# One block product fewer in three of sixteen projection units, weight low parts in place, and an output bias added by DMA

## The chip, the cores and the metric

One core of a Trainium2 chip runs the whole program. The metric is the device time of one execution in microseconds, given as the median over runs; a profiled execution gives the rows.

## What is computed

A decoder trunk of two layers on 256 tokens with D = 2048, all in float32. Layer 0 is an RG-LRU block, layer 1 latent attention over keys and values shared by all its heads; each is followed by a SwiGLU feed-forward (FFN) of width 5632. What matters here are the two output projections, 256 x 2048 by 2048 x 2048, each added to the residual stream h:

```python
def rglru_block(...):
    ...
    return (jax.nn.gelu(gate_br) * rec) @ w_out + b_out

def mla_block(...):
    ...
    return o.reshape(bsz, seq, N_HEADS * V_D) @ w_o

h = h + rglru_block(...)   # layer 0
h = h + mla_block(...)     # layer 1
h = h + swiglu(rmsnorm(h, norm_ffn[layer]), ffn_w_in[layer], ffn_w_out[layer])
```

## The kernel before

**Precision.** Every float32 operand is split into a high part (rounded to fp32r, on ACT: `split`, line 555) and a low part (the difference, on DVE: line 1005). A product is three matmuls of 128x128 by 128x512: high by high, high by low, low by high (`product`, line 1731). PE is fed in this way in all stages.

**Chunks.** Weights come in chunks of 1 MB, a `raw` tile of 4 x 512 columns in a ring of four slots, loaded by SP's DMA queue (`load`, line 362), one DMA per chunk, in program order. ACT writes `w_hi`, DVE the low part. `raw_lo` lies at the same address as `raw`: where the low part is written to `raw_lo` (the FFN stages), a load must wait until PE has used the chunk (`in_place`, semaphore `chunk_used`); where it goes to `w_lo`, a load waits only for DVE (`w_lo_done`).

**A projection** (`project`, `projection_unit`; d = 0 for the LRU, d = 2 for attention) is 16 units of one chunk each, in two halves of eight: half 0 gives columns 0 to 1023 of the result, half 1 the rest. A unit covers two tiles of 128 rows of the weight: 2 x 2 x 2 products, 24 matmuls, into four of the eight PSUM banks. In the last unit of a half banks end one after another, and DVE adds each to h (`results_to_h`, line 1121, four instructions). PE does the transposes of h for the next stage inside units 13 and 14. The activations ("stationary" operands) are split in groups of four tiles, ACT at line 597 and DVE at line 1031. In attention's projection units 0 and 1 are made in two parts (`half_units`), between the last heads' transposes, scores and outputs, which PE, ACT and DVE do at the same time (`pair`).

**The FFN** has an up stage (`up`) and a down stage (`two_pass`, 44 units in two halves). Some of its units are already made with seven products in place of eight (`sum_unit`), by the known scheme for 2 x 2 blocks with sums of blocks. DVE makes sums of the activation's blocks (`down_sums`, line 1083 on) and of the weight's blocks (`sums`, lines 1041 to 1046), ACT and DVE split them (`split_sums`, lines 616 to 625 and 1051 to 1058). Four more banks hold the terms shared by two results; after the last such unit of a half ACT copies one of them (`p1_out`, line 646) and DVE adds them up (`shared_add`, lines 1066 to 1071) and to h (`shared_to_h`, lines 1164 and 1167). The shared banks of one half are the result banks of the other. So in half 1 PE waits, ahead of the first unit with sums, until the four copies of half 0 are done (`h_done`). In the down stage such units are 2, 5, 7, 10, 12, 15 and 17 of each half.

**Order of the work.** Each engine's program is written out by hand. ACT and DVE run four chunks ahead of PE: in iteration n of `project` they first do what belongs to unit n, then split chunk n + 4:

```python
for n in range(KT - 4):
    if n in (1, 3) or n == d == 0:
        g = (n + 3) // 2
        stationary(g, wo_slot(g) if d else act_slot(g), DOWN_G0[d] + g + 1)
    if n == KT // 2 - 1:
        results_to_h(d, 0, KT // 2)
    split((DOWN_C[d] + n + 4) // 4, n % 4)
```

`into_next` then splits the first four chunks of the stage behind, with the activation tiles of that stage (line 565 on ACT, 1010 on DVE) between them.

**The bias** of the LRU's projection: POOL loads it to `bout`, spread over 128 partitions, once the LRU's gated activations are done (line 1646), and adds it to the two row tiles of h (line 1649); DVE waits for that before its first copy to h.

## Time and profile before

| | us |
|---|---|
| median of 3 runs | 1996.56 |
| lowest, highest | 1995.83, 1996.84 |
| the profiled execution, its own time | 1996.43 |
| its span | 1994.6 |
| granted TensorE clock, mean | 1.0 |
| first projection (PE) | 227.5 to 316.3 |
| attention's projection (PE) | 1191.0 to 1289.1 |
| DMA read | 375.08 MB, 189 GB/s |

The span is from the first to the last instruction that the profile records; 1.8 us of the execution's time lie around it. A row of a timeline gives start, duration, engine, line and names; a figure in brackets is the idle time of the engine ahead of it and what ended it. Matmuls are pipelined and their recorded durations overlap, so PE's pace is read from the starts or from a count over a stretch.

### The profile page before, as it was taken

The page shows a single profiled execution, that of the slowest core. Times are in us where ns is not written, and L with a number is a line of the kernel's source. Part 1 is how long each engine was busy: PE and PEld are TensorE (multiplying, and loading weights), DVE is VectorE, ACT ScalarE, POOL GpSimd, SP SyncE. Part 2 cuts the span into 40 slices and gives each one's busy share as a digit, 9 for nine tenths or more (in the row PEclk, how much of TensorE's full clock was granted, in tenths as well). Part 3 has the DMA queues.
Part 4 walks back from the last instruction along what each step waited for, and adds up shares of the span by engine and source line. Part 5 has one row for each costly group of instructions (what it writes and reads, how often), then busy time and mean ns, then how long its engine had stood idle before and what let it go on. Part 6 is the DMA issues. An engine that isn't in the chain of part 4 may idle for free.

```text
span 1994.6 us, 26207 instructions
## 1 busy us (share of the span) xinstructions
PE 1974.2 (99%) x9907; PEld 1683.8 (84%) x9907; DVE 1649.1 (83%) x1849; ACT 1136.6 (57%) x1356; POOL 76.5 (4%) x113
## 2 busy tenths in 40 slices
PE   7999999999999999999999999999999999999999
PEld 7999988888888888888898888888888888888887
DVE  6868655788888889999976886468988898899897
ACT  5478445555555556556676664455555555556564
POOL 1140200000000000000001110000000000000000
PEclk9999999999999999999999999999999999999999
DMA  8564663556556565565565435355656556655554
GB/s 278 170 206 158 206 212 115 199 193 202 197 191 209 191 204 194 195 206 192 209 201 169 127 126 185 111 189 192 205 194 205 194 191 208 193 196 203 200 202 168
DMA packets 159488, 378.21 MB, mean 190 GB/s; under 512 B 6154, under 2 KB 10516, under 8 KB 159028
## 3 DMA queue, kind: packets, MB, share of 16 engines
q1 hardware_dynamic: 158960, 376.02, 56.4%
q0 software_dynamic: 272, 1.13, 0.2%
q8 instruction: 48, 0.79, 0.2%
q14 instruction: 28, 0.23, 0.0%
q10 hardware_dynamic: 180, 0.05, 0.0%
HBM read 375.08 MB, written 2.10 MB: 189 GB/s over the span
## 4 chain that ended last, share of the span: by engine, by line
PE 89%; issue 5%; DVE 2%; ACT 1%; DMA 1%; POOL 1%; POOLq 0%; SPq 0%; DVEq 0%; ACTq 0%
PE bank L1731 75%; PE bank L1912 10%; PE bank L1692 2%; PE bank L1724 1%; PE bank L1715 1%; DVE w_lo L1005 0%; POOL stats L1676 0%; DMA h<-in_x 0%; ACT w_hi L555 0%; DMA raw<-in_ffn_w_in 0%; DMA raw<-in_ffn_w_out 0%; PE bank L1894 0%; ACT gtmp L687 0%; ACT w_hi L618 0%; ACT w_lo L621 0%
## 5 line engine op out<-in xcount | busy, mean ns | idle before, releaser
L1731 PE MATMUL bank<-w_hi,act_hi 128*128 128x512 f32 x1840 | 720.2, 391 | 1.7 <-issue 1.5
L1731 PE MATMUL bank<-w_hi,act_lo 128*128 128x512 f32 x1840 | 716.4, 389 | 0.0
L555 ACT ACTIVATE w_hi<-raw 128x2048 fp32r<-128x2048 f32 (+2 forms) x271 | 509.8, 1884 | 331.6 <-DMA raw<-in_ffn_w_in 149.5
L1731 PE MATMUL bank<-raw_lo,act_hi 128*128 128x512 f32 x1584 | 616.4, 389 | 0.0
L1005 DVE TENSOR_TENSOR raw_lo<-raw,w_hi 128x2048 fp32r<-128x2048 f32 x176 | 401.8, 2288 | 112.6 <-ACT w_hi L555 110.5
L1731 PEld LDWEIGHTS bank<-w_hi,act_hi 128*128 128x128 f32 x1840 | 345.5, 188 | 74.9 <-issue 2.6
L1731 PEld LDWEIGHTS bank<-w_hi,act_lo 128*128 128x128 f32 x1840 | 345.4, 188 | 72.1
L1731 PEld LDWEIGHTS bank<-raw_lo,act_hi 128*128 128x128 f32 x1584 | 297.5, 188 | 60.5
L1005 DVE TENSOR_TENSOR w_lo<-raw,w_hi 128x2048 fp32r<-128x2048 f32 (+2 forms) x95 | 211.8, 2240 | 84.3 <-ACT w_hi L555 84.0
L1055 DVE TENSOR_TENSOR raw_lo<-raw,w_hi 128x2048 fp32r<-128x2048 f32 x88 | 201.0, 2284 | 0.0
L618 ACT ACTIVATE w_hi<-raw 128x1024 fp32r<-128x1024 f32 x88 | 93.0, 1057 | 130.0 <-DMA raw<-in_ffn_w_in 107.9
L1731 PE MATMUL bank<-w_lo,act_hi 128*128 128x512 f32 x432 | 153.9, 389 | 0.0
L1731 PE MATMUL bank<-w_lo 128*128 128x512 f32 x528 | 148.2, 389 | 0.0
L1912 PE MATMUL bank<-act_hi,w_hi 128*128 128x256 f32 x512 | 145.6, 284 | 0.0
L1912 PE MATMUL bank<-act_lo,w_hi 128*128 128x256 f32 x512 | 145.1, 283 | 0.0
L1912 PE MATMUL bank<-act_hi,w_lo 128*128 128x256 f32 x512 | 145.1, 283 | 0.0
L1731 PE MATMUL bank<-w_hi,w_lo 128*128 128x512 f32 x352 | 122.7, 389 | 0.0
L1731 PEld LDWEIGHTS bank<-w_lo 128*128 128x128 f32 x528 | 99.1, 188 | 20.6
L621 ACT ACTIVATE w_lo<-t_raw 128x1024 fp32r<-128x1024 f32 x88 | 92.5, 1051 | 35.7 <-DVE t_raw L1042 35.7
L1051 DVE TENSOR_TENSOR w_lo<-t_raw,w_lo 128x1024 fp32r<-128x1024 f32 x88 | 107.4, 1220 | 0.0
L1912 PEld LDWEIGHTS bank<-act_hi,w_hi 128*128 128x128 f32 x512 | 98.6, 193 | 0.1
L1912 PEld LDWEIGHTS bank<-act_lo,w_hi 128*128 128x128 f32 x512 | 98.6, 192 | 0.0
(230 smaller groups left out, 2440.5 us busy)
## 6 DMA issues: line engine op xcount, KB each, us to landing
raw<-in_ffn_w_in SPq DMA_DIRECT2D x176, 1024.0 KB, 5.3
raw<-in_ffn_w_out SPq DMA_DIRECT2D x88, 1024.0 KB, 4.9
raw<-in_lru_w_in SPq DMA_DIRECT2D x32, 1024.0 KB, 5.4
raw<-in_lru_w_out SPq DMA_DIRECT2D x16, 1024.0 KB, 5.4
raw<-in_w_o SPq DMA_DIRECT2D x16, 1024.0 KB, 5.0
raw<-in_w_ukv SPq DMA_DIRECT2D x8, 1024.0 KB, 5.4
raw<-in_w_uq SPq DMA_DIRECT2D x8, 768.0 KB, 4.5
raw<-in_w_dkv SPq DMA_DIRECT2D x8, 576.0 KB, 4.3
```

Of the source, the lines that this page charges most:

```text
L555: A.activation(flat_chunk(w_hi, s, size), flat_chunk(raw, s, size), ACT.Copy).then_inc(w_hi_done, 1)
L618: A.activation(w_hi[s][:, first, :], raw[s][:, first, :], ACT.Copy)
L621: A.activation(sum_hi_tiles(e)[:, 0:2, :], sum_tiles(t_raw, e)[:, 0:2, :], ACT.Copy).then_inc(sum_hi, 1)
L1005: V.tensor_tensor(flat_chunk(to, s, size), flat_chunk(raw, s, size), flat_chunk(w_hi, s, size).bitcast(F32), ALU.subtract).then_inc(w_lo_d ...
L1051: V.tensor_tensor(sum_tiles(w_lo_t, e)[:, 0:2, :], sum_tiles(t_raw, e)[:, 0:2, :], sum_hi_tiles(e)[:, 0:2, :].bitcast(F32), ALU.subtract)
L1055: V.tensor_tensor(flat_chunk(raw_lo, s, KC * W), flat_chunk(raw, s, KC * W), flat_chunk(w_hi, s, KC * W).bitcast(F32), ALU.subtract)
L1692: i = T.matmul(outs[t], x_part, wp, start=first and n == 0, stop=last and n == 2)
L1715: i = T.transpose(hT_psum(d, b, q)[:, t * P:(t + 1) * P], h[:, t, k * P:(k + 1) * P], ident[:, :])
L1724: i = T.transpose(banks[q // 2][:, (q % 2) * SEQ + t * P:(q % 2) * SEQ + (t + 1) * P], gtmp[:, t, q * P:(q + 1) * P], ident[:, :])
L1731: i = T.matmul(bank[:, :], x_part, w_part, start=first and n == 0, stop=last and n == 2)
L1912: i = T.matmul(lru_bank(idx, q), w_part, x_part, start=first and kk == kks[0] and n == 0, stop=last and kk == kks[-1] and n == 2)
```

## The change

- In each projection units 4, 9 and 11 (`PROJ_SUMS`: unit 4 of half 0, units 1 and 3 of half 1) are made with sums: 21 matmuls each. DVE makes the sums of activation and weight blocks for them, ACT and DVE split them, and after units 4 and 11 the shared terms are added up and to h, as in the down stage. In half 1 PE waits for the four copies of half 0 ahead of unit 9; the transposes in unit 13 wait for the shared banks of half 1 to be read (`u_done`).
- In both projections the low parts are written to `raw_lo`. The loads of the projections from their fifth chunk on, and the first four of the up stage, wait for `chunk_used`.
- `bout` and POOL's additions are gone. POOL issues two DMAs, one for each row tile, that read the bias row for 128 partitions and add it to h; DVE waits for them before its first write to h.
- The rest of the diff renumbers semaphores' values and moves `shared_to_h`, `p1_out` and the activation sums into functions that both stages call.

```diff
@@ -87,8 +87,14 @@
 DOWN_SUMS = (2, 5, 7, 10, 12, 15, 17)
 
 UP_TILES, DOWN_TILES = (0, 1, 2, 3), (0, 2, 1, 3)
-SUM_BLOCKS = S_BLOCKS + 2
-SUMS = len(S_UNITS) * S_BLOCKS + 2 * len(DOWN_SUMS)
+
+PROJ_SUMS = ((4,), (1, 3))
+PROJ_ALL = len(PROJ_SUMS[0]) + len(PROJ_SUMS[1])
+
+SUM_BLOCKS = 2 + S_BLOCKS + 2
+A_SUMS = PROJ_ALL + 2 * len(DOWN_SUMS)
+SUMS = len(S_UNITS) * S_BLOCKS + A_SUMS
+U_DONE = FB + 4
 
 
...
@@ -387,7 +391,7 @@
                          raw[u % 4].rearrange("p (f k) n -> p f k n", f=2), in_place)
 
                 for u in range(8):
-                    unit(0, u, slice(0, W), u >= 4)
+                    unit(0, u, slice(0, W), True)
                 with sp_.Fori(1, FB) as i:
                     for u in range(8):
                         unit(i, u, bass.ds(i * W, W), True)
...
@@ -398,7 +402,7 @@
                     half, v = divmod(n, units)
                     v = (v + turn * half) % units
                     load((c0 + n) // 4, n % 4, by_pass[:, half, 2 * v:2 * v + 2, :],
-                         raw[n % 4].rearrange("p (k f) n -> p k (f n)", k=2), in_place)
+                         raw[n % 4].rearrange("p (k f) n -> p k (f n)", k=2), in_place or n >= 4)
 
             two_pass(a["lru_w_out"][0], C_LOUT, KT // 2, False)
...
+
+        def proj_sum_no(n):
+
+
+            half, v = divmod(n, KT // 2)
+            return len(PROJ_SUMS[0]) * half + PROJ_SUMS[half].index(v) if v in PROJ_SUMS[half] else None
 
         def banks_of(odd):
 
@@ -530,6 +540,10 @@
 
             banks = banks_of((half + d) % 2 == 1)[0]
             return banks if d % 2 else [banks[n] for n in (0, 2, 1, 3)]
+
+        def shared_banks(d, half):
+
+            return banks_of((half + d) % 2 == 1)[1]
 
         def sum_tiles(t, e):
 
...
                 else:
                     split((DOWN_C[2 * f + 1] + n) // 4, n % 4)
+
+            def p1_out(d, half, n):
+
+                act.wait_ge(chunk_used, DOWN_C[d] + n + 1)
+                act.wait_ge(h_shared, 2 * d + half)
+                A.activation(gtmp[:, 0, :], shared_banks(d, half)[0][:, :], ACT.Copy).then_inc(p1_done, 1)
+
+            def proj_split(d, n):
+
+                m, s, no = (DOWN_C[d] + n) // 4, n % 4, proj_sum_no(n)
+                if no is None:
+                    split(m, s)
+                else:
+                    split_sums(m, s, SUMS * (d // 2) + no, no % 2, DOWN_TILES, A_SUMS * (d // 2) + no, no % 3)
 
             def two_pass(f):
                 d = 2 * f + 1
                 c0 = DOWN_C[d]
-
-                def p1_out(n, half):
-
-                    act.wait_ge(chunk_used, c0 + n + 1)
-                    act.wait_ge(h_shared, 2 * f + half)
-                    A.activation(gtmp[:, 0, :], banks_of(half == 0)[1][0][:, :], ACT.Copy).then_inc(p1_done, 1)
 
                 for n in range(DOWN_UNITS - 4):
                     half, v = divmod(n, PASS_UNITS)
                     if n == 0:
                         gT_out(FB - 1, FB * (f + 1), ps[0:2])
                     if v == DOWN_SUMS[-1]:
-                        p1_out(n, half)
+                        p1_out(d, half, n)
                     if n % 2:
                         stationary(d, (n + 3) // 2, act_slot((n + 3) // 2))
                     if half == 1 and v == 1 and d < 3:
...
@@ -676,10 +697,13 @@
                     if n in (1, 3) or n == d == 0:
                         g = (n + 3) // 2
                         stationary(d, g, wo_slot(g) if d else act_slot(g))
+                    half, v = divmod(n, KT // 2)
+                    if v == PROJ_SUMS[half][-1]:
+                        p1_out(d, half, n)
                     if n == KT // 2 + 1:
                         squares(d, 0)
                         squares(d, 1)
-                    split((DOWN_C[d] + n + 4) // 4, n % 4)
+                    proj_split(d, n + 4)
                 into_next(d, DOWN_C[d] + KT)
 
             def up(f, c0, d):
...
@@ -996,10 +1020,13 @@
         def _(dve):
             V = nc.vector
 
-            def split(m, s, of_pair=False, to=w_lo):
+            def split(m, s, of_pair=False, to=None):
 
                 if isinstance(m, int) and 4 * m + s >= CHUNKS:
                     return
+                if to is None:
+                    n = 4 * m + s if isinstance(m, int) else 0
+                    to = raw_lo if C_LOUT <= n < C_DKV or n >= C_WO else w_lo
                 size = chunk_size(4 * m + s if isinstance(m, int) else s + (C_PAIR if of_pair else 0))
                 dve.wait_ge(w_hi_done, 4 * m + s + 1)
                 V.tensor_tensor(flat_chunk(to, s, size), flat_chunk(raw, s, size),
...
@@ -1087,6 +1110,40 @@
                                        op0=ALU.mult, op1=ALU.subtract).then_inc(g_sum_step, 1)
                 dve.wait_ge(g_sum_step, 2 * o + 2)
                 V.tensor_tensor(s_raw[:, j, 3, :], a12, s_raw[:, j, 1, :], ALU.add).then_inc(g_sum, 1)
+
+            def activation_sums_lo(o, j):
+
+                dve.wait_ge(g_sum_hi, o + 1)
+                V.tensor_tensor(s_lo[:, j, :, :], s_raw[:, j, :, :], s_hi[:, j, :, :].bitcast(F32),
+                                ALU.subtract).then_inc(g_sum_lo, 1)
+
+            def proj_sums(d, n):
+
+                no, half, v = proj_sum_no(n), n // (KT // 2), n % (KT // 2)
+                m, s = (DOWN_C[d] + n) // 4, n % 4
+                k0 = 2 * ((v + KT // 4 * half) % (KT // 2)) if d else 2 * v
+                source_ready(dve, d, k0 // 4)
+                dve.wait_ge(chunk_used, 4 * m + s - 3)
+                activation_sums(k0, A_SUMS * (d // 2) + no, no % 3)
+                sums(m, s, SUMS * (d // 2) + no, no % 2, DOWN_TILES)
+
+            def proj_split(d, n):
+
+                m, s, no = (DOWN_C[d] + n) // 4, n % 4, proj_sum_no(n)
+                if no is None:
+                    split(m, s)
+                else:
+                    activation_sums_lo(A_SUMS * (d // 2) + no, no % 3)
+                    split_sums(m, s, SUMS * (d // 2) + no, no % 2)
+
+            def down_sums(f, n):
+
+                d, g_no = 2 * f + 1, down_sum_no(n)
+                v, o, j = n % PASS_UNITS, A_SUMS * f + PROJ_ALL + g_no, g_no % 3
+                m, s = (DOWN_C[d] + n) // 4, n % 4
+                dve.wait_ge(gT_act, FB * f + v // 2 + 1)
+                dve.wait_ge(chunk_used, 4 * m + s - 3)
+                activation_sums(2 * v, o, j)
                 sums(m, s, down_unit_no(f, n), g_no % 2, DOWN_TILES)
 
             def down_split(f, n):
...
@@ -1107,10 +1161,7 @@
             def results_to_h(d, half, units):
 
                 result = pass_banks(d, half)
-                if d % 2:
-                    dve.wait_ge(h_shared, d + half)
-                elif d == 0 and half == 0:
-                    dve.wait_ge(bout_added, 1)
+                dve.wait_ge(h_shared, 2 * d + half + 1)
                 for b in (0, 1):
                     for t in range(NT):
                         if b + t < 2:
@@ -1141,38 +1192,48 @@
                         act_tiles(d, 2)
                     split((c_next + n) // 4, n, to=w_lo if d == 1 else raw_lo)
 
+            def shared_to_h(d, half):
+
+                f = d // 2
+                before = S_BLOCKS + 2 if d % 2 else 0
+                shared_add(shared_banks(d, half), SUM_BLOCKS * f + before + half,
+                           U_DONE * f + (FB + 2 if d % 2 else 0) + half)
+                if d == half == 0:
+                    dve.wait_ge(bout_added, 16 * NT)
+                for t in range(NT):
+                    hb = h[:, t, (2 * half) * W:(2 * half + 1) * W]
+                    V.tensor_tensor(hb, hb, gtmp[:, t, :], ALU.add)
+                for t in range(NT):
+                    hb = h[:, t, (2 * half + 1) * W:(2 * half + 2) * W]
+                    i = V.tensor_tensor(hb, hb, mix[:, t, :], ALU.subtract)
+                i.then_inc(h_shared, 1)
+
             def project(d):
                 for n in range(KT - 4):
+                    half, v = divmod(n, KT // 2)
+                    if v == PROJ_SUMS[half][-1]:
+                        if half:
+                            dve.wait_ge(h_sq, NB * d + 2)
+                        shared_to_h(d, half)
                     if n in (1, 3) or n == d == 0:
                         g = (n + 3) // 2
                         stationary(g, wo_slot(g) if d else act_slot(g), DOWN_G0[d] + g + 1)
                     if n == KT // 2 - 1:
                         results_to_h(d, 0, KT // 2)
-                    split((DOWN_C[d] + n + 4) // 4, n % 4)
+                    if proj_sum_no(n + 4) is not None:
+                        proj_sums(d, n + 4)
+                    proj_split(d, n + 4)
                 into_next(d, DOWN_C[d] + KT, KT // 2)
 
...
                 d = 2 * f + 1
-
-                def shared_to_h(half):
-
-                    n = 4 * f + 2 * half
-                    shared_add(banks_of(half == 0)[1], SUM_BLOCKS * f + S_BLOCKS + half,
-                               (FB + 2) * f + FB + half)
-                    for t in range(NT):
-                        hb = h[:, t, (2 * half) * W:(2 * half + 1) * W]
-                        V.tensor_tensor(hb, hb, gtmp[:, t, :], ALU.add)
-                    for t in range(NT):
-                        hb = h[:, t, (2 * half + 1) * W:(2 * half + 2) * W]
-                        i = V.tensor_tensor(hb, hb, mix[:, t, :], ALU.subtract)
-                    i.then_inc(h_shared, 1)
...
@@ -1642,12 +1703,10 @@
                 pool.wait_ge(act_hi_done, HI0["lru"] + 16 + 4 * (n + 1))
                 G.tensor_tensor(feat[:, 2 * n:2 * n + 2, :], feat[:, 2 * n:2 * n + 2, :],
                                 gate_in[n % 4], ALU.mult).then_inc(ix_done, 1)
-            pool.wait_ge(y_done, 4)
-            pool.dma_start(bout[:, :], a["lru_b_out"][0:1, :].broadcast_to([P, D])).then_inc(bout_in, 16)
-            pool.wait_ge(bout_in, 16)
             for t in range(NT):
-                i = G.tensor_tensor(h[:, t, :], h[:, t, :], bout[:, :], ALU.add)
-            i.then_inc(bout_added, 1)
+
+                pool.dma_start(h[:, t, :], a["lru_b_out"][0:1, :].broadcast_to([P, D]),
+                               accum_op=ALU.add).then_inc(bout_added, 16)
             for d in (0, 1):
                 pool.wait_ge(ms_done, d + 1)
                 rstd(SS_T, RS + 2 * (d + 1), 2, D, rstd_done)
...
@@ -1821,21 +1880,34 @@
                     pe.wait_ge(st_lo, DOWN_G0[d] + v // 2 + 1)
                 if d == 0 and v == 0:
                     pe.wait_ge(act_hi_done, HI0[0] - 4 * (1 - half))
-                elif d == 2 and n == KT // 2:
-                    pe.wait_ge(s_max, 2 * PAIRS)
-                    pe.wait_ge(o_done, PAIRS)
+                elif n == PROJ_SUMS[0][0]:
+                    if d:
+                        pe.wait_ge(s_max, 2 * PAIRS)
+                        pe.wait_ge(o_done, PAIRS)
+                    else:
+                        pe.wait_ge(act_hi_done, HI0[0])
+                if v == 0 and half:
+                    pe.wait_ge(u_done, U_DONE * (d // 2) + 1)
                 pe.wait_ge(w_lo_done, DOWN_C[d] + n + 1)
-                if v == KT // 2 - 1:
-                    i = last_unit(s, k0, result, w_lo)
+                no = proj_sum_no(n)
+                if no is not None:
+                    pe.wait_ge(g_sum_lo, A_SUMS * (d // 2) + no + 1)
+                    if n == KT // 2 + PROJ_SUMS[1][0]:
+                        pe.wait_ge(h_done, NB * d + 2)
+                    i = sum_unit(s, no % 2, no % 3, k0, result, shared_banks(d, half), v == PROJ_SUMS[half][0],
+                                 v == PROJ_SUMS[half][-1], tiles=DOWN_TILES)
+                elif v == KT // 2 - 1:
+                    i = last_unit(s, k0, result, raw_lo)
                 elif between or half and v in (5, 6):
-                    plain_unit(s, k0, result, False, False, (0,), DOWN_TILES, w_lo)
+                    plain_unit(s, k0, result, False, False, (0,), DOWN_TILES, raw_lo)
                     if between:
                         between()
                     else:
+                        pe.wait_ge(u_done, U_DONE * (d // 2) + 2)
                         transpose_h(d, v - 5)
-                    i = plain_unit(s, k0, result, False, False, (1,), DOWN_TILES, w_lo)
+                    i = plain_unit(s, k0, result, False, False, (1,), DOWN_TILES, raw_lo)
                 else:
-                    i = plain_unit(s, k0, result, v == 0, False, tiles=DOWN_TILES, lo=w_lo)
+                    i = plain_unit(s, k0, result, v == 0, False, tiles=DOWN_TILES, lo=raw_lo)
                 i.then_inc(chunk_used, 1)
 
             def project(d, n0=0):
```

## Rows read from the trace of the kernel before

**Rows 1.** The page: busy us (share of span) and instructions by engine

```profile
PE 1974.2 (99%) x9907; PEld 1683.8 (84%) x9907; DVE 1649.1 (83%) x1849; ACT 1136.6 (57%) x1356; POOL 76.5 (4%) x113
```

**Rows 2.** The chain that ended last, in order of time: start us, us, what

```profile
39.54 72.20 PE bank L1912 x600
...
227.62 73.47 PE bank L1731 x324
...
1214.02 59.89 PE bank L1731 x264
```

**Rows 3.** PE's waits: engine line, releaser: us in total, times, longest

```profile
PE bank L1731 <- issue: 1.5, 2, 0.7
```

**Rows 4.** Timeline (start us, us, what) of PE, ACT, SP behind LRU's unit 0

```profile
232.92 0.39 PE L1731 MATMUL bank<-w_hi,act_hi 128*128 128x512 f32 x1
...
233.18 1.92 ACT L555 ACTIVATE w_hi<-raw 128x2048 fp32r<-128x2048 f32 x1 [1.20 <-PE bank L1731]
...
233.38 4.44 SPq L362 DMA_DIRECT2D raw<-in_lru_w_out  x2
```

**Rows 5.** DMA issues: KB each, median us from issue to landing

```profile
raw<-in_lru_w_out SPq DMA_DIRECT2D x16, 1024.0 KB, 5.4
raw<-in_w_o SPq DMA_DIRECT2D x16, 1024.0 KB, 5.0
...
bout<-in_lru_b_out POOLq DMA_DIRECT2D x1, 1024.0 KB, 5.0
```

**Rows 6.** Timeline of DVE, FFN down stage: sums, low parts, copies to h

```profile
902.67 0.28 DVE L1083 TENSOR_TENSOR t_raw<-feat_all 128x128 f32<-128x128 f32 x1
...
906.86 1.23 DVE L1051 TENSOR_TENSOR w_lo<-t_raw,w_lo 128x1024 fp32r<-128x1024 f32 x1
...
910.81 1.22 DVE L1031 TENSOR_TENSOR act_lo<-feat_all,act_hi 128x1024 fp32r<-128x1024 f32 x1
911.94 2.47 DVE L1121 TENSOR_TENSOR h<-h,bank 128x512 f32<-128x512 f32 x4
914.34 4.48 DVE L1005 TENSOR_TENSOR raw_lo<-raw,w_hi 128x2048 fp32r<-128x2048 f32 x2
```

**Rows 7.** Timeline of DVE, same stage: shared terms, first instruction and the next

```profile
886.15 0.68 DVE L1066 TENSOR_TENSOR utmp<-gtmp,bank 128x512 f32<-128x512 f32 x1
...
891.32 1.22 DVE L1031 TENSOR_TENSOR act_lo<-feat_all,act_hi 128x1024 fp32r<-128x1024 f32 x1
```

**Rows 8.** Timeline of PE: the second half's first sum unit, same stage

```profile
914.57 0.47 PE L1731 MATMUL bank<-w_hi,act_hi 128*128 128x512 f32 x1
```

**Rows 9.** Timeline of PE: attention's projection, unit 0's second half and unit 4

```profile
1203.57 0.48 PE L1731 MATMUL bank<-w_hi,act_hi 128*128 128x512 f32 x1
...
1222.06 0.39 PE L1731 MATMUL bank<-w_hi,act_hi 128*128 128x512 f32 x1
```

**Rows 10.** Timeline of ACT: two steps of a sum unit; last head's output

```profile
903.78 0.63 ACT L616 ACTIVATE w_lo<-t_raw 128x512 fp32r<-128x512 f32 x1 [3.35 <-PE bank L1731]
...
905.79 1.04 ACT L621 ACTIVATE w_lo<-t_raw 128x1024 fp32r<-128x1024 f32 x1
...
1214.06 0.60 ACT L970 ACTIVATE feat_all<-bank 128x512 f32<-128x512 f32 x1 [3.58 <-PE bank L2039]
```

**Rows 11.** Timeline of POOL, DVE: the bias, and the low part beside it

```profile
235.88 11.61 POOL L1649 TENSOR_TENSOR h<-h,bout 128x2048 f32<-128x2048 f32 x2 [4.52 <-DMA bout<-in_lru_b_out]
...
237.34 5.65 DVE L1031 TENSOR_TENSOR act_lo<-feat_all,act_hi 128x1024 fp32r<-128x1024 f32 x1
```

**Rows 12.** Timeline of DVE: four low parts at the entry of up

```profile
310.01 1.66 DVE L1010 SCALAR_TENSOR_TENSOR act_lo<-bank,cols,act_hi 128x256 fp32r<-128x256 f32 x4 [0.98 <-ACT feat_all L570]
```

**Rows 13.** Timeline of PE: its first work, and matmuls of 256 columns

```profile
12.22 3.79 PE L1894 MATMUL bank<-diag,h 128*128 128x128 f32 x16 [2.28 <-DVE diag L1311]
...
16.45 0.41 PE L1912 MATMUL bank<-act_hi,w_hi 128*128 128x256 f32 x1
16.66 0.41 PE L1912 MATMUL bank<-act_lo,w_hi 128*128 128x256 f32 x1
```

51 lines of the change are left out of this document (20 added, 31 removed).

## The prediction, made before the changed kernel was run

> **What bounds the kernel now.** I read the page first [rows 1]: PE is busy 99% of the span, DVE 83%, ACT 57%, POOL 4%. The chain of waits comes next [rows 2]: in the first projection it is PE for 73.47 us without a break, 324 matmuls of 128x512, and in the attention's for 59.89 us, 264 matmuls. Both give 0.2268 us from one matmul to the next; a plain unit of 24 is 5.44 us. The list of PE's waits [rows 3] has no projection in it: line 1731, which holds every projection and FFN matmul, waited 1.5 us in two waits, 0.7 us the longest. So the time is a count of matmuls, and what a change saves there is kept only while the chunks, and the banks, are ready when PE comes to them. The other engines I followed on the timelines.
>
> **Fewer matmuls.** A unit with sums has 7 products of 3 matmuls in place of 8, so 21 for 24. Three units in each of two projections: 6 x 3 x 0.2268 = **4.08 us less**. This is sure, and it is PE's own path.
>
> **Loads that start later.** Before, low parts went to another buffer and a load waited only for DVE's subtraction. Now they overwrite the raw weights, and the load of chunk n waits until PE has used chunk n-4. I call T(n) the start of the matmul behind unit n. T(0) is 232.92; ACT, waiting for the same unit, starts at 233.18 and SP issues a load at 233.38 [rows 4], so 0.46 us after T. Landing takes 5.4 us (LRU) or 5.0 us (w_o) [rows 5]. With 1.92 us on ACT [rows 4] and 2.29 us on DVE, a plain chunk is ready at T(n-4) + 10.1, and needed at T(n-1), 16.3 us after T(n-4). For that alone the cost is nothing: the three units between cover it, with 6 us left. Without that cover each late microsecond would be PE's.
>
> **DVE's added work.** It now has, per projection, three times the 8.14 us of a unit with sums where a plain chunk costs 2.2 us: 902.67 to 910.81 [rows 6]. Twice it has the shared terms, 886.15 to 891.32, 5.17 us [rows 7]. A plain unit asks 2.29 us of DVE in 5.44 us of PE, so the total fits; the order does not. The second half uses the first half's result banks as its shared banks, so PE waits, ahead of unit 9, for the four result copies. In DVE's program these stand behind the shared terms (after unit 4), chunk 8, the sums and split of chunk 9, and chunk 10. The FFN has two plain units between the halves' border and its first sum, and no chunk is split between those sums and the copies; here it is one unit, with chunk 10 in between.
>
> First projection: T(3) = 232.92 + 3 x 5.44 = 249.2. Chunk 7 is issued at 249.7, lands at 255.1, DVE is done with it at 259.4. Then 5.2 (shared), 2.2 (chunk 8), 8.1 (chunk 9), 2.2 (chunk 10, two in 4.48) and 2.4 us (the copies, 911.94 to 914.34) [rows 6], none of which waits for a load, end at 279.5; PE would go on at 279.7. It wants to at T(8) = 249.2 + 4.76 + 4 x 5.44 = 275.8. **A wait of 3.9 us**; 3.5 if the load lands in 5.0. I take 3.7. The FFN shows that such a handover has nothing to spare even with one unit more of cover: the copies end at 914.4 [rows 6] and PE starts the sum unit that wants them at 914.57 [rows 8].
>
> After that wait everything behind it is later by the same amount. Chunk 11 (sums 279.5 to 287.6) is needed two units on, at 289.9. The shared terms after unit 11 give the banks free some 1 us before the transposes in unit 13 want them. I cost both at nothing; their cover is 2 and 1 us.
>
> Attention's projection: units 0 and 1 are made in halves around the last heads. Unit 0's second half starts at 1203.57 and T(0) is 12 matmuls later, 1206.3; T(3) is 1222.06 [rows 9]. Chunk 4, the first with sums, lands at 1206.3 + 0.46 + 5.0 = 1211.8. ACT comes to it only behind the last head's output, some 0.5 us after 1214.06 (0.60 us, the next step overlapping it by 0.1) [rows 10]. In the FFN, ACT's step began at 903.78 and released DVE's low parts at 906.84 (905.79 + 1.05); DVE took from 906.86 to 910.81 [rows 6]. So 7.0 us from ACT's start: 1221.6. Behind it in DVE's queue is the stationary's low part, which PE also needs for unit 4: 1.13 us (910.81 to 911.94) [rows 6], to 1222.8. **A wait of 0.85 us** (T(3) is 1222.06). Before, that chunk was split at once on ACT's return and PE came later than both. Then the same sum as above: chunk 7 done at 1222.1 + 0.46 + 5.0 + 4.3 = 1231.8, plus 20.1 us and 0.15 = 1252.0, against T(8) = 1222.9 + 26.5 = 1249.4. **A wait of 2.6 us**. Here I use w_o's own landing.
>
> **Bias.** The POOL additions took 11.61 us, and DVE's low part beside them took 5.65 us where others take 1.2 [rows 11]. PE's chain did not break [rows 2], so this is worth nothing before; with sums on chunk 4 it would have mattered, and it is gone. In place stand two DMAs of 1 MB on POOL's queue, issued once POOL's gate products are done, a good while before the first projection; behind them on that queue is only the work on the row norms that stood there before. The trace has no DMA that adds. The nearest is the bias load, 5.0 us to landing [rows 5]; the lower end is nothing, as nobody reads h until 259 us and PE didn't wait for the additions before; the upper end is 10 us, were each to hold up the weight loads by its whole 5 us. I take nothing, since the bias load itself ran beside the first projection's loads without a break in PE's chain.
>
> **Entry of the up stage.** Its first four loads also wait for use now. An estimate from the steps above: the second of them is split by T(13) + 10.1, DVE's four low parts of a tile row behind it take 1.66 us [rows 12], so T(13) + 11.8; PE needs them after one unit with 8 transposes and one without, near T(13) + 11.8 too. Ends: nothing, and the 1.66 us. I take nothing, as it is just in time.
>
> **Sum.** -4.08 + 3.7 + 0.85 + 2.6 = +3.1 us. Against the profiled execution, 1996.43 us (span 1994.6), this is 1999.5; that execution lies 0.13 us below the median of 1996.56, which I leave out. A difference of 0.2%, 4.0 us, is about what can be told from none: below 1992.57 is faster, above 2000.55 slower.
>
> **Rivals.**
> *All waits hidden.* The DVE chain would have to be 4 us shorter. For it: the FFN's second stage runs the same helpers, and there line 1731's longest wait is 0.7 us [rows 3]. Against: it has a unit more of cover. Time 1996.43 - 4.08 = 1992.4, hardly over the bound. Chance 0.10.
> *Only the first projection waits.* The attention's loads land sooner and unit 4's own wait gives DVE time. Time 1996.4 - 4.1 + 3.7 = 1996.1. Chance 0.12.
> *The clock falls in the wait (slower).* Place: ahead of unit 9. PE's work sets in at 12.22, after an idle 2.28 us and a start with little in it, and at 16.45 and 16.66 matmuls of 256 columns still start 0.21 us apart [rows 13]; 600 later ones take 0.120 each [rows 2]. The first is the pace of 1.2 GHz, the second that of 2.4. Half of the 4.4 us between 12.22 and 16.66 is 2.2 us for each fall. Inside the run the longest wait of the main line is 0.7 us [rows 3], so whether 3.7 is enough can't be read; that is where it decides. One fall gives 1999.5 + 2.2 = 2001.7. Chance 0.12. The Trainium skill ("TensorE: Matmul & The Clock Gate", Part 1) says that an idle array falls back to half its clock and that activity releases it.
> *The adding DMAs hold up weight loads.* Half of the upper end above, 5 us, gives 2004.5. Chance 0.05.
> The remaining 0.61 is the forecast, with its own range of 1998.0 to 2001.0: landings 0.4 us either way, the up entry's 1.7 us above.
>
> **The numbers.** Range 1995.3 to 2002.3: it holds the forecast, the one-wait case and most of the clock case, and leaves out the full gain, the DMA case and two falls of the clock, some 0.17. Faster: 0.08 of the first rival. Slower: the clock, the DMAs and 0.10 of the forecast's upper end, 0.27. The rest, 0.65, is no difference.
>
> **What would show it.** Each projection, 384 matmuls of 128x512 by the code, has 375. A wait of PE on DVE's copies to h of 3 to 4 us about 43 us into the first projection, with PE starting within 0.2 us of their end; one of 2 to 3 us in the attention's, and one under 1 us on the stationary's low part ahead of its unit 4. DVE's long act_lo of 5.65 us gone. I am wrong if PE reaches unit 9 without a wait, if it is the chunk rather than the copies that it waits for, or if the matmuls behind the wait are 0.4 us apart.

## The result, and the profile of the changed kernel

The changed kernel takes 2001.0 us (median of 15 runs, 1999.2 to 2002.23), the kernel before 1996.83 us beside it (15 runs): a ratio of 1.0021, 95% interval [1.0013, 1.0029]. It is 4.2 us slower, just past the 4.0 us that the prediction took for the least that can be told from none, and the interval reaches below that mark. The forecast was 1999.5 us in a range of 1995.3 to 2002.3. The profiled execution takes 2000.20 us (span 1998.4 us), 3.8 us more than that of before.

The page's first part, against [rows 1]:

```profile
PE 1972.0 (99%) x9889; PEld 1681.4 (84%) x9889; DVE 1694.6 (85%) x1947; ACT 1152.4 (58%) x1390; POOL 65.8 (3%) x112
```

PE has 18 matmuls fewer (9907 to 9889), as it should: 18 x 0.2268 = 4.08 us of work is gone. DVE has 45.5 us more. PE's waits show where the saving went, against [rows 3]; columns are engine, line, releaser: us in total, times, longest.

```profile
PE bank L1790 <- DVE h L1172: 5.3, 2, 3.3
PE bank L1790 <- issue: 1.5, 2, 0.7
PE bank L1790 <- DVE act_lo L1058: 0.8, 2, 0.6
```

Line 1790 is the old line 1731 (`product`), line 1172 the old 1121 (the copies to h). The copies are waited for twice, once in each projection, and a stationary's low part once for 0.6 us, in attention's; none of these waits was there before. (The other 0.2 us of the last row lie outside both projections; PE of the kernel before has such a wait of 0.2 us too.) The timeline of DVE around the first handover:

```profile
274.43 2.29 DVE L1032 TENSOR_TENSOR raw_lo<-raw,w_hi 128x2048 fp32r<-128x2048 f32 x1
276.63 2.48 DVE L1172 TENSOR_TENSOR h<-h,bank 128x512 f32<-128x512 f32 x4
279.02 0.29 DVE L1106 TENSOR_TENSOR t_raw<-feat_all 128x128 f32<-128x128 f32 x1
```

and that of PE:

```profile
279.25 0.47 PE L1790 MATMUL bank<-w_hi,act_hi 128*128 128x512 f32 x1 [3.26 <-DVE h L1172]
...
281.38 0.63 PE L1790 MATMUL bank<-w_hi,w_lo 128*128 128x512 f32 x1
281.81 0.63 PE L1790 MATMUL bank<-raw_lo,w_lo 128*128 128x512 f32 x1
282.24 1.05 PE L1790 MATMUL bank<-w_hi,w_lo 128*128 128x512 f32 x2
```

Chunk 10 is split, then the copies run to 279.11, and PE starts unit 9 0.14 us later. By PE's starts the gap is 3.41 us (275.84, where the matmul behind unit 8 would start at the usual pace, to 279.25); in the text below "gap" is always that, some 0.15 us more than the bracket. And behind it the matmuls start 0.43 us apart, not 0.2268. The granted clock, in windows over that place (the last three columns are granted clock, DMA share, GB/s):

```profile
270.00:279.25 9.25, 5.99 (x27) 4.66 (x26) 9.25 (x11) 3.29 (x4) 0.00 (x0) 1.00 0.53 173
279.25:281.00 1.75, 1.75 (x6) 1.37 (x7) 1.72 (x6) 0.87 (x2) 0.00 (x0) 0.69 0.74 297
281.00:283.00 2.00, 2.00 (x6) 1.61 (x5) 1.93 (x4) 2.00 (x3) 0.00 (x0) 0.50 0.00 0
283.00:285.00 2.00, 2.00 (x9) 1.62 (x8) 2.00 (x3) 2.00 (x4) 0.00 (x0) 0.92 0.00 0
```

It is 1.00 up to the end of the wait, and 0.50, the level of 1.2 GHz, from 281 to 283, with PE already at work. The chain that ended last, in order of time (start us, us, what), holds both losses, and the attention's:

```profile
249.50 5.22 DMA raw<-in_lru_w_out
...
254.75 1.93 ACT w_hi L569
...
256.70 2.29 DVE raw_lo L1032
...
276.71 2.40 DVE h L1172 x4
...
279.25 25.00 PE bank L1790 x102
...
1254.23 23.39 PE bank L1790 x102
```

It leaves PE for the load of chunk 7, ACT's and DVE's splits of it, and from there runs along DVE, without a wait for any other engine, to the copies. That load waits for PE because the low parts are now written in place. In the kernel before it was issued at 233.38, and ACT split the chunk as soon as PE had used chunk 3:

```profile
249.50 1.92 ACT L555 ACTIVATE w_hi<-raw 128x2048 fp32r<-128x2048 f32 x1 [2.58 <-PE bank L1731]
```

PE is done with chunk 3 at the same time in both kernels, but in the changed one ACT waits for the load, which was issued only then:

```profile
254.75 1.92 ACT L569 ACTIVATE w_hi<-raw 128x2048 fp32r<-128x2048 f32 x1 [2.47 <-DMA raw<-in_lru_w_out]
```

So ACT's split of chunk 7, with which DVE's queue to the copies begins, starts 5.25 us later than in the kernel before, which is more than PE's gap. Ahead of the low parts of chunks 6 and 7 DVE was idle for 2.27 and 1.91 us, until ACT had the high part.

Behind the copies 102 matmuls take 25.00 us. In attention's projection the same 102, also behind a gap but at the full clock, take 23.39, so the fallen clock cost **1.6 us**. (102 x 0.2268 = 23.13 would be too low a measure: such a stretch holds the whole duration of its last matmul, and the first starts behind a wait are a little further apart.) Attention's two gaps on PE's timeline:

```profile
1225.37 0.50 PE L1790 MATMUL bank<-w_hi,act_hi 128*128 128x512 f32 x1 [0.62 <-DVE act_lo L1058]
...
1254.23 0.47 PE L1790 MATMUL bank<-w_hi,act_hi 128*128 128x512 f32 x1 [2.06 <-DVE h L1172]
```

0.78 us ahead of unit 4 and 2.21 us ahead of unit 9. PE's transposes of h give a landmark in each projection. In the first they come in the chain at 304.25 instead of 301.09, 3.16 us later by then; the parts say -9 x 0.2268 + 3.41 + 1.6 = 3.0. In the second they come at 1277.63 instead of 1273.91, 3.72 us later. Over the whole program -4.08 + 3.41 + 1.6 + 0.78 + 2.21 = +3.9; the profiled executions differ by 3.8, the medians by 4.2. All 15 executions show a mean granted clock under 1.000: eleven 0.999, as the profiled one, and the four slowest (2001.53 to 2002.23) 0.998. So the clock falls in each, and in the four it probably falls once more; no profile shows where.

The bias, in the DMA issues (KB each, median us from issue to landing):

```profile
h<-in_lru_b_out POOLq DMA_DIRECT2D x2, 1024.0 KB, 11.5
```

### The profile page after: what moved, and what is told of

It reads as the page before. It is cut to its first block, busy times and chain, and to the rows that moved or that the text cites. A ratio compares the mean times of both kernels' runs of the same rounds, so it can differ in the third digit from the quotient of the medians.

```text
span 1998.4 us, 26356 instructions
## 1 busy us (share of the span) xinstructions
PE 1972.0 (99%) x9889; PEld 1681.4 (84%) x9889; DVE 1694.6 (85%) x1947; ACT 1152.4 (58%) x1390; POOL 65.8 (3%) x112
## 4 chain that ended last, share of the span: by engine, by line
PE 87%; issue 5%; DVE 4%; ACT 1%; DMA 1%; POOL 1%; POOLq 0%; SPq 0%; DVEq 0%; ACTq 0%
PE bank L1790 73%; PE bank L1984 10%; PE bank L1751 2%; DVE raw_lo L1032 1%; PE bank L1783 1%; PE bank L1774 1%; ACT w_hi L569 0%; DMA h<-in_x 0%; POOL stats L1735 0%; DVE h L1172 0%; DMA raw<-in_lru_w_out 0%; DMA raw<-in_ffn_w_out 0%; DMA raw<-in_w_o 0%; DVE w_lo L1032 0%; PE bank L1966 0%
## 5 line engine op out<-in xcount | busy, mean ns | idle before, releaser
L1790 PE MATMUL bank<-w_hi,act_hi 128*128 128x512 f32 x1804 | 706.4, 392 | 7.6 <-DVE h L1172 5.3
L1790 PE MATMUL bank<-w_hi,act_lo 128*128 128x512 f32 x1804 | 702.6, 389 | 0.0
L1790 PE MATMUL bank<-raw_lo,act_hi 128*128 128x512 f32 x1804 | 701.9, 389 | 0.0
L569 ACT ACTIVATE w_hi<-raw 128x2048 fp32r<-128x2048 f32 (+2 forms) x265 | 498.2, 1883 | 300.2 <-DMA raw<-in_ffn_w_in 134.6
L1032 DVE TENSOR_TENSOR raw_lo<-raw,w_hi 128x2048 fp32r<-128x2048 f32 x202 | 461.5, 2289 | 131.2 <-ACT w_hi L569 129.0
L1790 PEld LDWEIGHTS bank<-raw_lo,act_hi 128*128 128x128 f32 x1804 | 338.9, 188 | 68.7
L1082 DVE TENSOR_TENSOR raw_lo<-raw,w_hi 128x2048 fp32r<-128x2048 f32 x94 | 214.8, 2285 | 0.0
L1032 DVE TENSOR_TENSOR w_lo<-raw,w_hi 128x2048 fp32r<-128x2048 f32 (+2 forms) x63 | 134.5, 2146 | 28.7 <-ACT w_hi L569 28.6
L1790 PE MATMUL bank<-w_lo 128*128 128x512 f32 x564 | 158.4, 389 | 0.0
L1790 PE MATMUL bank<-w_hi,w_lo 128*128 128x512 f32 x376 | 131.7, 391 | 0.0
L629 ACT ACTIVATE w_lo<-t_raw 128x512 fp32r<-128x512 f32 x34 | 21.5, 633 | 145.4 <-DVE t_raw L1112 145.4
```

Source lines behind the costliest of these rows:

```text
L569: A.activation(flat_chunk(w_hi, s, size), flat_chunk(raw, s, size), ACT.Copy).then_inc(w_hi_done, 1)
L629: A.activation(s_hi[:, j, :, :], s_raw[:, j, :, :], ACT.Copy).then_inc(g_sum_hi, 1)
L1032: V.tensor_tensor(flat_chunk(to, s, size), flat_chunk(raw, s, size), flat_chunk(w_hi, s, size).bitcast(F32), ALU.subtract).then_inc(w_lo_d ...
L1082: V.tensor_tensor(flat_chunk(raw_lo, s, KC * W), flat_chunk(raw, s, KC * W), flat_chunk(w_hi, s, KC * W).bitcast(F32), ALU.subtract)
L1790: i = T.matmul(bank[:, :], x_part, w_part, start=first and n == 0, stop=last and n == 2)
```

## The experiments

Ten kernels ran, each in five rounds beside the kernel before. Edits are against the changed kernel unless said; "..." marks parts of them left out. The kernel before moved by up to 0.7 us between these comparisons, so where two kernels of different comparisons are set against each other, it is each one's difference to the kernel before beside it that counts (+4.17 us for the changed kernel).

### Copies first, and the wait inside the unit

```diff
-                    if n == KT // 2 - 1:
+                    if n == KT // 2 - 2:
                         results_to_h(d, 0, KT // 2)
```

> The changed kernel with one move in DVE's program: the four copies of the first half to h stand ahead of chunk 10's low part instead of behind it. Theory (PE's wait ahead of unit 9 is DVE's chain in its order, and the fallen clock behind it is a consequence of that wait's length): the wait in the first projection shrinks by the 2.2 us of one low part, from 3.4 to 1.2 us, the one in the attention's from 2.2 to about 0.1 us, the clock stays at 1.00 and the 102 matmuls behind the first wait take 23.2 us in place of 25.0. In all 2001.0 - 2.2 - 2.1 - 1.9 = 1994.8 us, 2 us under the kernel before. Rival 1 (the clock falls for another reason, the pattern of the sum unit): the waits shrink, the matmuls at 279 stay 0.43 us apart, 1996.7 us. Rival 2 (PE waits for the chunk or the shared banks, not for the copies): the wait stays at 3.4 us and moves to another row, 2001 us.

The other leaves DVE alone and moves PE's wait for the copies behind the three products of unit 9 that write to result banks only:

```diff
...
-                    if n == KT // 2 + PROJ_SUMS[1][0]:
-                        pe.wait_ge(h_done, NB * d + 2)
                     i = sum_unit(s, no % 2, no % 3, k0, result, shared_banks(d, half), v == PROJ_SUMS[half][0],
-                                 v == PROJ_SUMS[half][-1], tiles=DOWN_TILES)
+                                 v == PROJ_SUMS[half][-1], tiles=DOWN_TILES,
+                                 between=(lambda: pe.wait_ge(h_done, NB * d + 2))
+                                 if n == KT // 2 + PROJ_SUMS[1][0] else None)
```

> The changed kernel with PE's wait for the copies moved inside unit 9, behind its three products that write result banks (9 matmuls, 2.04 us). DVE's order is unchanged. Theory: 2.04 us of each wait are covered, 1.4 us are left in the first projection and 0.2 us in the attention's; no wait is long enough to lower the clock; 2001.0 - 2.04 - 2.04 - 1.9 = 1995.0 us. Rival (only the total of DVE's work counts, and PE waits later for chunk 10 or 11 instead): 1.4 us plus a new wait of about 2 us at unit 10 or 11, 1997 us or above.

Copies first: 1994.5 us (11 runs), ratio 0.9991 [0.9982, 1.0] to the kernel before. Wait inside: 1994.96 us (11 runs), 0.9994 [0.9985, 1.0003]. Against the kernel before, these are -1.67 and -1.21 us where the changed kernel has +4.17. The waits on the copies that are left, in the list of copies first:

```profile
PE bank L1790 <- DVE h L1172: 1.1, 1, 1.1
```

and its chain behind that wait:

```profile
277.14 23.51 PE bank L1790 x102
```

The gap is 1.22 us (1.38 us with the wait inside), the 102 matmuls behind it run at full pace, and attention's gap ahead of unit 9 is gone in both. So for copies first (3.41 - 1.22) + 1.6 + 2.21 = 6.0 us, against 5.8 measured, and for the wait inside 5.9 against 5.4. All executions of both show a mean granted clock of 1.000: the fall goes with the length of the wait, and not with the sums in unit 9. The handover's waits and the fall are most of the loss, and the place of the copies in DVE's queue, or of the wait for them in PE's, decides them. What is left is the 1.22 us here and attention's 0.78 us ahead of unit 4.

### The other two parts alone, on the kernel before

In-place low parts (and with them the later loads) without sums:

```diff
-                    unit(0, u, slice(0, W), u >= 4)
+                    unit(0, u, slice(0, W), True)
...
-                         raw[n % 4].rearrange("p (k f) n -> p k (f n)", k=2), in_place)
+                         raw[n % 4].rearrange("p (k f) n -> p k (f n)", k=2), in_place or n >= 4)
...
```

(The rest makes DVE write the projections' low parts to `raw_lo` and PE read them there.)

> The kernel before with the low parts of both projections written over the raw weights and nothing else: the loads wait for PE's use of the chunk four back. Theory: each chunk is ready 10 us after its slot is free and wanted after 16.3 us, so PE waits nowhere in the projections and the time is that of before, 1996.8 us within 0.5. Rival (the later loads cost something at the entry of the up stage or at the attention's border): up to 1.7 us more, with a wait of line 1731 on DVE's act_lo near 316 or 1289 us.

The two adding DMAs without the rest:

```diff
-            pool.wait_ge(y_done, 4)
-            pool.dma_start(bout[:, :], a["lru_b_out"][0:1, :].broadcast_to([P, D])).then_inc(bout_in, 16)
-            pool.wait_ge(bout_in, 16)
             for t in range(NT):
-                i = G.tensor_tensor(h[:, t, :], h[:, t, :], bout[:, :], ALU.add)
-            i.then_inc(bout_added, 1)
+                pool.dma_start(h[:, t, :], a["lru_b_out"][0:1, :].broadcast_to([P, D]),
+                               accum_op=ALU.add).then_inc(bout_added, 16)
...
```

> The kernel before with the bias added by two DMAs and nothing else. Theory: PE never waited for POOL's additions and does not wait for the DMAs, so the time is that of before, 1996.8 us within 0.5; only DVE's act_lo of 5.65 us near 237 us goes back to 1.2. Rival (the adding DMAs hold up weight loads): a wait of PE between 139 and 160 us and up to 5 us more.

In place: 1996.27 us (11 runs), ratio 1.0001 [0.9992, 1.001]. Bias by DMA: 1996.92 us (11 runs), 1.0002 [0.9993, 1.0011]. Each chain has the first projection in one piece, as [rows 2] has; of in place:

```profile
228.35 73.47 PE bank L1734 x324
```

of the bias alone:

```profile
227.64 73.48 PE bank L1728 x324
```

Neither part costs anything by itself. That doesn't make the later loads free beside sums: there the chain to PE's gap begins with one of them, as shown above. A kernel with sums in which the plain chunks' loads don't wait for PE wasn't run, so how much of the gap would be left without the in-place low parts is not shown.

### A longer wait, and a shorter one

One more DVE instruction (an in-place maximum of a tile with itself, 128x2048, which changes nothing) ahead of the copies of the first projection only:

```diff
                     if n == KT // 2 - 1:
+                        if d == 0:
+                            V.tensor_tensor(feat[:, 16:24, :], feat[:, 16:24, :], feat[:, 16:24, :], ALU.max)
                         results_to_h(d, 0, KT // 2)
```

> The changed kernel with one idle DVE instruction more (a maximum of a tile with itself, 128x2048, 2.2 us) ahead of the copies in the first projection alone; it alters no value. Theory: the wait grows from 3.4 to 5.6 us, and the clock falls behind it as it does now. What the fall costs is open: 1.9 us again if a fall is one event of about the same length whatever the wait (2001.0 + 2.2 = 2003.2 us), up to 2.3 us. Rival (the clock's cost grows with the idle time): 25.0 us for the 102 matmuls behind it become 26 or more, 2004.3 us or above.

2003.79 us (5 runs), ratio 1.0037 [1.0023, 1.0051]. In the chain:

```profile
281.41 25.69 PE bank L1792 x102
...
1257.14 23.41 PE bank L1792 x102
```

The gap grew from 3.41 to 5.75 us, one DVE instruction, and the loss to the clock from 1.6 to 25.69 - 23.41 = 2.3 us (attention's 102 matmuls are the measure again): together 3.0, measured 2.9 by the differences to the kernel before. So a fall's cost isn't fixed: it grew by 0.7 us with the wait, where the theory had nothing and the rival 1 us or more, and the time lies between their 2003.2 and 2004.3. The fall begins within the wait here (window 279.25 to 281.00, no matmul in it):

```profile
279.25:281.00 1.75, 0.00 (x0) 0.00 (x0) 1.75 (x4) 0.00 (x0) 0.00 (x0) 0.56 0.63 257
```

The shorter one takes DVE's sums of the activations of units 9 and 11 (2 x 0.93 us) out of the stretch behind chunk 7, by making them two iterations earlier:

```diff
...
+                    if n in (2, 3):
+                        proj_sums(d, KT // 2 + PROJ_SUMS[1][n - 2], True)
                     if proj_sum_no(n + 4) is not None:
                         proj_sums(d, n + 4)
```

(with the flag, `proj_sums` makes the activation sums alone; without it, in half 1, the weight sums alone).

> The changed kernel in its own order, with one edit: DVE's sums of the activations of units 9 and 11 are made two iterations earlier, ahead of the low parts of chunks 6 and 7, so that 2 x 0.93 us leave the stretch between chunk 7 and the copies to h (only unit 9's 0.93 lies before the copies; unit 11's 0.93 lies behind them). Theory (the wait at the handover is the length of DVE's chain from chunk 7 to the copies, nothing else): the first projection's gap is 3.41 - 0.93 = 2.5 us and the attention's 2.21 - 0.93 = 1.3, and the gap ahead of attention's unit 4 stays at 0.8. The time is then 2001.0 - 1.9 = 1999.1 if the clock still falls in the 2.5 us, and 2001.0 - 1.9 - 1.9 = 1997.2 if it doesn't. Rival (the wait comes from the load of chunk 7 or from ACT, and DVE's work in the idle time pushes the low parts behind it): gaps of 3 us or more, 2001 us.

1999.81 us (11 runs), ratio 1.0016 [1.0007, 1.0025]. First projection: gap 2.61 us, forecast 2.5; and the clock still fell, at the same cost (25.00 us again). Attention: no gain at all; the gap was expected to shrink from 2.21 to 1.3 us and is 2.20, which is what the time lacks (1999.1 expected).

```profile
277.97 25.00 PE bank L1797 x102
...
1253.13 23.41 PE bank L1797 x102
```

DVE's timeline in attention's projection says why. In the changed kernel:

```profile
1229.63 1.22 DVE L1058 TENSOR_TENSOR act_lo<-feat_all,act_hi 128x1024 fp32r<-128x1024 f32 x1
1231.69 2.29 DVE L1032 TENSOR_TENSOR raw_lo<-raw,w_hi 128x2048 fp32r<-128x2048 f32 x1 [0.84 <-ACT w_hi L569]
```

and with the sums ahead:

```profile
1229.46 1.22 DVE L1058 TENSOR_TENSOR act_lo<-feat_all,act_hi 128x1024 fp32r<-128x1024 f32 x1
1230.60 0.28 DVE L1106 TENSOR_TENSOR t_raw<-feat_all 128x128 f32<-128x128 f32 x1
...
1231.53 2.29 DVE L1032 TENSOR_TENSOR raw_lo<-raw,w_hi 128x2048 fp32r<-128x2048 f32 x1
```

Between chunk 4 and chunk 7 DVE had 0.84 us idle in all, and 1.86 us of sums went in. They pushed chunk 7's low part about 1 us later against PE (from 6.3 to 7.3 us behind the start of unit 4), and the 0.93 us won behind it was spent. In the first projection DVE was idle for 2.27 and 1.91 us in the same iterations. What was moved into a gap is free only up to the gap.

### The bias on POOL again

```diff
...
+            pool.wait_ge(y_done, 4)
+            pool.dma_start(bout[:, :], a["lru_b_out"][0:1, :].broadcast_to([P, D])).then_inc(bout_in, 16)
+            pool.wait_ge(bout_in, 16)
             for t in range(NT):
-
-                pool.dma_start(h[:, t, :], a["lru_b_out"][0:1, :].broadcast_to([P, D]),
-                               accum_op=ALU.add).then_inc(bout_added, 16)
+                i = G.tensor_tensor(h[:, t, :], h[:, t, :], bout[:, :], ALU.add)
+            i.then_inc(bout_added, 1)
```

> The changed kernel with the bias again loaded to a buffer and added by POOL, as before. Theory: POOL's two additions (11.6 us from 236 us) now run beside DVE's sums and low parts of chunk 4, which took 8.1 us alone; beside POOL a low part took 5.65 us in place of 1.2. The chunk was ready at 245.8 and its stationary at 246.9, PE wants them at 249.5, so there are 2.6 us to spare; 4 to 8 us of slowing leave a wait of 1.5 to 5.5 us ahead of unit 4 and shift DVE's chain, 2003 to 2006 us. Rival (POOL's additions hinder DVE only in instructions with two operands in SBUF for a part of the time and the 2.6 us cover it): 2001 us, no wait ahead of unit 4.

2004.58 us (5 runs), ratio 1.0039 [1.0025, 1.0052]. DVE's timeline, and POOL's:

```profile
240.51 5.10 DVE L1071 TENSOR_TENSOR t_raw<-raw 128x512 f32<-128x512 f32 x1
245.64 0.69 DVE L1073 TENSOR_TENSOR raw<-t_raw,raw 128x512 f32<-128x512 f32 x1
```

```profile
235.41 9.65 POOL L1712 TENSOR_TENSOR h<-h,bout 128x2048 f32<-128x2048 f32 x2 [4.70 <-DMA bout<-in_lru_b_out]
```

The weight sum that runs beside POOL's additions takes 5.10 us and ends at 245.61, 0.55 us after them; its twin just behind takes 0.69. Here it lies on the chain to unit 4:

```profile
252.79 0.79 PE L1794 MATMUL bank<-w_hi,act_hi 128*128 128x512 f32 x1 [4.03 <-DVE act_lo L1060]
```

Behind it the granted clock is at its low level,

```profile
252.79:255.00 2.21, 2.21 (x5) 1.82 (x6) 2.21 (x2) 1.22 (x2) 0.00 (x0) 0.50 0.28 111
```

while the gap ahead of unit 9, 1.69 us, has no fall behind it. The Trainium skill ("SBUF — State Buffer", section "SBUF: two separate sides") has DVE and GpSimd share a port pair that one instruction holds to its end, for a DVE instruction with two SBUF inputs beside one of GpSimd that reads SBUF; the 5.10 us of an instruction that ends 0.55 us behind POOL's second addition agree. With sums on chunk 4 POOL's additions cost 2004.58 - 2001.0 = 3.6 us, all falls of the clock included, where on the kernel before they cost nothing.

### All together, and another place for the sums

Copies first, the wait inside unit 9, and in attention's unit 4 the wait for the stationary's low part put behind a product that doesn't read it:

```diff
...
+                if between:
+                    product(result[1], s4, b22, False, False)
+                    between()
...
-                product(result[1], s4, b22, False, False)
+                if not between:
+                    product(result[1], s4, b22, False, False)
+                if inner:
+                    inner()
...
```

> The changed kernel with the copies ahead of chunk 10, PE's wait for them inside unit 9, and in the attention's projection PE's wait for the stationary's low part behind unit 4's first product on sums (0.68 us). Theory: every wait that the change brought is covered but 0.1 us, so all of the 18 matmuls is kept: 1996.8 - 4.1 = 1992.7 us, and 4.1 us under the kernel before is just over what can be told from none. Rival (DVE's total is the bound and a new wait appears for chunk 11 or the shared banks at the transposes): 1994 us or above.

1995.1 us (11 runs), ratio 0.9992 [0.9983, 1.0001]: a miss, 1.6 us under the kernel before where 4.1 were expected, and no better than copies first alone. Its waits:

```profile
PE bank L1790 <- DVE w_lo L1085: 2.0, 2, 1.4
```

The waits on the copies and on unit 4 are gone, and PE waits for chunk 11's low parts in their place, 1.60 us at 287.68 and 0.73 us at 1259.24; -4.08 + 2.33 = -1.75 us. In both orders, this one and copies first alone, DVE is done with chunk 11 at 287.3 to 287.6.

Units 10 and 11 with sums instead of 9 and 11, in the changed kernel's own order:

```diff
-PROJ_SUMS = ((4,), (1, 3))
+PROJ_SUMS = ((4,), (2, 3))
```

> The changed kernel with the second half's sum units moved from 9 and 11 to 10 and 11, so that two plain units stand between the halves' border and the first of them, as in the FFN's down stage. Theory: PE wants the copies 5.4 us later and does not wait for them; DVE's sums for chunk 11 follow the copies at once, end at 287.2 and are wanted at 285.7, so a wait of 1.4 us on the low parts stands ahead of unit 11, under 0.3 us in the attention's; the clock stays. 2001.0 - 3.4 - 2.2 - 1.9 + 1.4 + 0.2 = 1995.1 us. Rival (it is DVE's load and not the place of the unit that sets the wait): 3 us or more ahead of unit 11, 1998 us or above.

1999.5 us (11 runs), ratio 1.0013 [1.0004, 1.0022]: a miss too, by the same engine. The waits are again on chunk 11, 2.20 and 1.99 us where 1.4 and under 0.3 were expected, and the clock fell behind the second:

```profile
287.91 13.24 PE bank L1790 x57
...
1261.06 14.85 PE bank L1790 x57
```

The same 57 matmuls take 1.6 us more behind the second.

If the total of DVE's work up to chunk 11 is the bound, the cure is to take work out of that stretch, on top of the reordering: all together, with the activation sums of units 9 and 11 ahead (the edit of the shorter wait above).

> The same work as e7_all, with DVE's sums of the activations of units 9 and 11 made two iterations earlier, in the idle time that DVE has ahead of the low parts of chunks 6 and 7 (about 2.3 and 1.9 us in the run of the changed kernel), so two instructions of 0.93 us leave the stretch in which DVE runs without a gap. Theory (the total of DVE's chain up to chunk 11 is the bound of every order tried): chunk 11 is ready 1.86 us earlier, the two waits for its low part (1.60 and 0.73 us in e7_all) go, and the time is 1995.1 - 2.3 = 1992.8 us, about 4 us under the kernel before. Rival (the idle time ahead is not free, or another engine's chain ends at about the same moment): waits of together over 1.5 us stay, and the time is 1994.5 us or more.

1992.36 us (11 runs, 1991.4 to 1993.32), ratio 0.9979 [0.997, 0.9988], as forecast (1992.8). The chain:

```profile
226.89 71.43 PE bank L1797 x315
...
1210.52 58.07 PE bank L1797 x255
```

Against [rows 2] these are the same stretches with nine matmuls fewer each, again without a break: 315 x 0.2268 = 71.4. The 4.08 us are kept, and this version beats both kernels: 4.4 us under the kernel before, 8.6 under the changed one. From the changed kernel on, a new order alone gave 5.8 us (copies first), and taking 1.86 us out of the stretch 2.7 more.

## Why the prediction was right, point by point

The time lies in the stated range, and the waits and their chain came as forecast. But one mechanism was left out, the fall of the clock, and one of the three signs of being wrong came true: the matmuls behind the wait are 0.43 us apart. The forecast of 1999.5 us is as near as it is partly by luck: the three waits were priced 0.75 us too high together (7.15 against 6.40), and the fall, priced at nothing, took 1.6 us. The outcome by the prediction's own bound is a slowing, though barely (2001.0 against 2000.55), to which it gave 0.27, and 0.65 to no difference.

- **18 matmuls fewer, -4.08 us:** right by count, and the last kernel keeps all of it.
- **Loads that start later, nothing:** right for the change alone (1.0001; the three units between covered it), and not beside sums. The handover's sum starts at chunk 7's load, issued when PE is done with chunk 3; it is this load that makes ACT split the chunk at 254.75 and not at 249.50. So the term is no separate cost, but part of the 3.7 us, and the text doesn't say so.
- **First projection, DVE's chain from chunk 7 to the copies, 3.7 us:** right. T(8) was forecast for 275.8 and lies at 275.84; the load landed in 5.22 us, between the two values used; the copies end at 279.11, forecast 279.5. Gap 3.41 us. One instruction more and one group less changed it as the chain says (5.75 and 2.61 us).
- **Attention's unit 4, 0.85 us; unit 9, 2.6 us:** 0.78 and 2.21 measured. A small slip stands in the reading of [rows 3]: that list has a third wait of line 1731, 0.2 us on a stationary's low part, which lies in neither projection.
- **Chunk 11, nothing:** right for the changed kernel only because PE came late. Its "cover of 2 us" was the wait itself: once the waits were taken away, it was the next to be late, by 1.60 us. The text named the cover and not that any cure would use it up.
- **Bias, nothing:** right in both kernels, though each DMA landed in 8.5 and 14.5 us where the nearest row had 5.0. What the additions would cost beside sums was left at "it would have mattered": 3.6 us.
- **Entry of the up stage, nothing:** right; the program is 3.16 us behind at the first transposes and 3.02 late in the FFN.
- **The clock in the wait, nothing:** this is the step that failed. The forecast left it out and gave it a chance of 0.12 as a rival, with 2.2 us for a fall and 2001.7 us in all. It fell in the first projection, for 1.6 us. With the terms as measured, -4.08 + 3.41 + 0.78 + 2.21 = +2.3 would be 1998.8; with the fall 2000.4 against the 2000.20 of the profile. The reason given for 0.12, that no wait in the run showed whether 3.7 us is enough, was no reason for a low chance: nothing spoke against it, and the only rows on an idle PE, at the start [rows 13], showed the low pace.

Where PE's clock falls is only partly settled. In the profiled executions every gap of 2.61 us or more (2.61, 3.41, 4.2, 5.75) was followed by the low level, none of 1.69 or less was, and between them it went both ways, in different kernels: 2.21, 2.21, 2.20 and 2.20 us without, 2.11 and 1.99 us with. The same kernel goes both ways too, from one execution to the next. With units 10 and 11, three of eleven executions have a mean granted clock of 1.000 and are the fastest (1997.24 to 1998.37 us), the other eight have 0.998 or 0.999 and take 1998.97 to 2000.83. With the shorter wait, one of eleven has 1.000 and is the fastest (1998.28 us), which suggests that even a gap of about 2.6 us isn't always followed by a fall; only one execution of each kernel has a full profile. The gap's length alone doesn't decide; what does wasn't found.

## What to carry to other kernels

When an engine runs through every idle moment between one load and a handover, add up its whole queue from that load on: that sum, not the place of single waits, is the bound. A new order removes the wait only up to the next item that is due: here it won 5.8 us and stopped at chunk 11. What is left goes with work taken out of the stretch, into idle time that is long enough to hold it. And price a new wait of TensorE of some 2 us or more with a possible fall of its clock behind it: here 1.6 us on gaps of 2.0 to 3.4, and 2.3 on one of 5.75.

## What was not expected of the hardware

- **The clock falls behind short waits, after work has resumed.** With the bias on POOL, attention's gap of 2.11 us was followed by it:

```profile
1256.80:1259.00 2.20, 2.18 (x8) 1.79 (x9) 2.13 (x7) 1.30 (x2) 0.00 (x0) 0.79 0.99 408
1259.00:1261.00 2.00, 2.00 (x6) 1.53 (x5) 1.97 (x4) 2.00 (x4) 0.00 (x0) 0.50 0.06 25
```

  PE starts at 1256.82 and its matmuls are at the slow pace only from about 1258 on; 102 of them take 25.00 us, the same as behind gaps of 2.61 and 3.41 us and 1.6 us more than without a fall. Behind 1.99 us it was 14.85 - 13.24 = 1.6 us too.
- **The DMAs that add landed late.** 1 MB of a broadcast row added to h landed 8.5 us after its issue, its twin 14.5 us after, against 5.0 for the plain load [rows 5]. No engine waited for them. They are two together, issued at 139 us, and the plain load was one, at about 230 us, so that it is the adding which costs is not shown.
